# Relative position rows laid out on the host and loaded in one transfer; memory rows scaled ahead of the copy of the norm weights

### Which function is being tuned?

```python
def rmsnorm(x, g):
    xf = x.astype(jnp.float32)
    y = xf * lax.rsqrt(jnp.mean(xf * xf, axis=-1, keepdims=True) + EPS)
    return (y * g.astype(jnp.float32)).astype(x.dtype)

# neighbourhood attention, for one grid row r; rpb is (8 heads, 15, 31)
        dr = rs + jnp.arange(kr) - r + (NA_WIN_R - 1)
        bias = rpb[:, dr][:, :, bias_c]
        logits = logits + bias.transpose(0, 2, 1, 3)[None]

# memory attention, mem is (256, 1024)
    kv = rmsnorm(mem, g_mem) @ w_mem_kv

# the whole
        n = rmsnorm(h, g_mix[l])
        z = n @ w_in[l]
        ...
        h = h + merged @ w_out[l]
        h = h + expert_choice_ffn(rmsnorm(h, g_ffn[l]), ...)
    return rmsnorm(h, g_final)
```

### Which lines change?

The host lays out, for each of 128 partitions (a column c and a row r of the grid inside a tile), the eight bias rows of each head as one run of 248 numbers, shifted by c + 1 inside a pitch of 280. One transfer brings this into toep; the DRAM scratch, its zeroing, the 8 writes and the 16 reads are gone, and GpSimd reads toep with a stride of 31. The loads of the third and fourth weight block stand right behind that transfer. The transposition of the norm weights moves on TensorE behind the first transposition of memory rows, and the copy of the norm weights moves on VectorE behind the scaling of the memory rows.

```diff
-        toep = at("toep", [P, NA_HEADS, ROWS, TOEP_U], 96 * K)
+        toep = at("toep", [P, NA_HEADS, RPB_PITCH], 96 * K)
...
@@ sync
-            sp.wait_ge(rpb_zeroed, 16)
-            for r in range(ROWS):
-                src = bass.AP(tensor=ins["na_rpb"].tensor, offset=(WIN_R - 1 - r) * RPB_C,
-                              ap=[[RPB_R * RPB_C, NA_HEADS], [RPB_C, ROWS], [1, RPB_C]])
-                sp.dma_start(rpb_rows[r, :, RPB_PAD:RPB_PAD + RPB_C].rearrange("(h k) n -> h k n", h=NA_HEADS), src).then_inc(rpb_in, 16)
+            sp.dma_start(toep[:], ins["rpb_rows"]).then_inc(toep_in, 16)
             load_job(2)
-            sp.wait_ge(rpb_in, 16 * ROWS)
-            for c in range(COLS_PER_TILE):
-                src = bass.AP(tensor=rpb_rows.tensor, offset=RPB_PAD - 1 - c,
-                              ap=[[NA_HEADS * ROWS * RPB_PITCH, ROWS], [RPB_PITCH, NA_HEADS * ROWS], [1, TOEP_U]])
-                sp.dma_start(toep[ROWS * c:ROWS * (c + 1)].rearrange("p h k u -> p (h k) u"), src).then_inc(toep_in, 16)
-                if c == COLS_PER_TILE // 2 - 1:
-                    load_job(3)
+            load_job(3)
@@ gpsimd
-            pool.memset(rpb_zeros[:], 0.0).then_inc(zeros_ready, 1)
...
-                                 toep[:, :, :, u0:u0 + COLS_PER_TILE].rearrange("p h r c -> p h c r")).then_inc(pool_seq, 1)
+                                 toep[:, :, u0:u0 + RPB_RUN].rearrange("p h (r v) -> p h v r", v=RPB_C)[:, :, 0:COLS_PER_TILE]).then_inc(pool_seq, 1)
@@ scalar
-            act.wait_ge(zeros_ready, 1)
-            act.dma_start(rpb_rows.rearrange("a b n -> (a b n)").rearrange("(p n) -> p n", p=P), rpb_zeros[:]).then_inc(rpb_zeroed, 16)
@@ tensor
-            pe.wait_ge(gains_in, 80)
             pe.wait_ge(ident_ready, 1)
-            pe.transpose(TR[0][:, 0:GAIN_ROWS], gain_rows[:], ident[0:GAIN_ROWS, 0:GAIN_ROWS]).then_inc(gain_ps, 1)
...
                     last.then_inc(acc_done, 1)
+                    if args == (0,) and kind == "memT":
+                        pe.wait_ge(gains_in, 80)
+                        pe.transpose(TR[0][:, 0:GAIN_ROWS], gain_rows[:], ident[0:GAIN_ROWS, 0:GAIN_ROWS]).then_inc(gain_ps, 1)
@@ vector
-            dve.wait_ge(gain_ps, 1)
-            dve.tensor_copy(gain_t[:, 0:GAIN_ROWS], TR[0][:, 0:GAIN_ROWS]).then_inc(gain_ready, 1)
-            dve.wait_ge(gain_ready, 1)
...
                     scale_rows(st[1])
+                    if st[1] == "mem":
+                        dve.wait_ge(gain_ps, 1)
+                        dve.tensor_copy(gain_t[:, 0:GAIN_ROWS], TR[0][:, 0:GAIN_ROWS]).then_inc(gain_ready, 1)
+                        dve.wait_ge(gain_ready, 1)
@@ host
+def laid_out_bias(na_rpb):
+    rows = np.zeros((P, NA_HEADS, RPB_PITCH), na_rpb.dtype)
+    for p in range(P):
+        c, r = divmod(p, ROWS)
+        run = na_rpb[0, :, WIN_R - 1 - r:WIN_R - 1 - r + ROWS, :].reshape(NA_HEADS, RPB_RUN)
+        rows[p, :, c + 1:c + 1 + RPB_RUN] = run
+    return rows
```

More of the change, by code:

```diff
@@ L64 @@
 RPB_R, RPB_C = 2 * WIN_R - 1, 2 * WIN_C - 1
-TOEP_U = 3 * COLS_PER_TILE
-RPB_PITCH, RPB_PAD = 64, 16
-RPB_BUF = ROWS * NA_HEADS * ROWS * RPB_PITCH
+RPB_RUN = ROWS * RPB_C
+RPB_PITCH = 2 * COLS_PER_TILE + RPB_RUN
 SLOT_FIRST, SLOT_PREV, SLOT_MID, SLOT_NEXT, SLOT_LAST = range(5)
@@ L406, in build @@
         junk = at("junk", [P, D], 192 * K)
-        rpb_zeros = at("rpb_zeros", [P, RPB_BUF // P], 204 * K)
         rms_root = at("rms_root", [P, S], 154 * K)
@@ L485, in build @@
         ACC, SC, TR = bank[0:3], bank[3:6], bank[6:8]
-        rpb_rows = nc.dram_tensor("rpb_rows", (ROWS, NA_HEADS * ROWS, RPB_PITCH), F32, kind="Internal").ap()
         hn_rows = nc.dram_tensor("hn_rows", (S, D), F32, kind="Internal").ap()
@@ L491, in sem @@
             return ctx.enter_context(nc.semaphore(name))
-        gains_in, rpb_zeroed, rpb_in, toep_in = (sem(x) for x in ("gains_in", "rpb_zeroed", "rpb_in", "toep_in"))
+        gains_in, toep_in = (sem(x) for x in ("gains_in", "toep_in"))
         mem_in = [sem(f"mem_in{m}") for m in range(MB)]
@@ L498, in build @@
         w_hi_ready, w_lo_ready = sem("w_hi_ready"), sem("w_lo_ready")
-        const_ready, zeros_ready, ident_ready, table_ready, pool_seq = (sem(x) for x in ("const_ready", "zeros_ready", "ident_ready", "table_ready", "pool_seq"))
+        const_ready, ident_ready, table_ready, pool_seq = (sem(x) for x in ("const_ready", "ident_ready", "table_ready", "pool_seq"))
         gain_ps, gain_ready = sem("gain_ps"), sem("gain_ready")
@@ L719, in _ @@
                                pattern=[[-1, P]], channel_multiplier=1).then_inc(ident_ready, 1)
-            pool.wait_ge(toep_in, 16 * COLS_PER_TILE)
+            pool.wait_ge(toep_in, 16)
             seq = 1
@@ L1544 @@
     given = {name: np.ascontiguousarray(inputs[name]) for name in INPUTS}
+    given["rpb_rows"] = laid_out_bias(given.pop("na_rpb"))
     given.update(shape_constants())
```

### Where does the old version spend its time?

The page is one execution under the profiler, slowest core; times in us unless marked ns, Lnnn a source line. Parts: engine busy times, 40 slices in busy tenths (PEclk is TensorE's granted clock), DMA queues, the critical chain, the costliest instruction groups (busy, mean ns, idle before and its releaser), DMA issues.

```text
span 1148.4 us, 12804 instructions
## 1 busy us (share of the span) xinstructions
PE 986.1 (86%) x5077; PEld 599.1 (52%) x5077; DVE 450.0 (39%) x773; ACT 316.8 (28%) x579; POOL 42.0 (4%) x39
## 2 busy tenths in 40 slices
PE   4669999996899999999979269999896969889794
PEld 4558966763555888888879123333332323323231
DVE  3322377657676223344431713232322232323134
ACT  5232466554466323323322200110100101000002
POOL 0080000001000000000000000000000000000000
PEclk9889999999999999999989789999898989989898
DMA  9842120011110132332299659999999999999994
GB/s 236 91 139 92 56 92 15 26 40 55 58 53 1 38 110 76 108 110 74 74 300 408 247 215 409 409 409 409 410 409 409 410 409 410 409 410 409 410 409 166
DMA packets 102534, 258.99 MB, mean 226 GB/s; under 512 B 13821, under 2 KB 46490, under 8 KB 102490
## 3 DMA queue, kind: packets, MB, share of 16 engines
q1 hardware_dynamic: 101098, 253.92, 60.6%
q0 software_dynamic: 1152, 4.19, 1.0%
q10 hardware_dynamic: 240, 0.26, 0.1%
HBM read 254.04 MB, written 4.39 MB: 225 GB/s over the span
## 4 chain that ended last, share of the span: by engine, by line
PE 63%; DMA 13%; SPq 10%; DVE 9%; issue 3%; ACT 2%; DVEq 0%; ACTq 0%; POOLq 0%
PE bank L1213 13%; DMA down_w<-in_w_down 11%; PE bank L975 11%; PE bank L976 10%; PE bank L977 10%; PE bank L1237 8%; SPq L634 5%; SPq L628 2%; PE bank L1039 2%; PE bank L997 2%; PE bank L1194 2%; PE bank L1005 2%; DMA h_tok<-in_x 1%; SPq L621 1%; ACT w_hi L772 1%
## 5 line engine op out<-in xcount | busy, mean ns | idle before, releaser
L1213 PE MATMUL bank<-gu_w,xs_t 128*64 128x512 f32 x1024 | 229.8, 597 | 0.0
L1237 PE MATMUL bank<-down_w,hidden_t 128*64 128x512 f32 x512 | 124.7, 643 | 46.3 <-DMA down_w<-in_w_down 39.6
L1266 DVE TENSOR_TENSOR w_lo<-w_raw,w_hi 128x2048 fp32r<-128x2048 f32 (+4 forms) x68 | 94.2, 1389 | 159.4 <-ACT w_hi L772 159.3
L1213 PEld LDWEIGHTS bank<-gu_w,xs_t 128*64 128x64 f32 x1024 | 71.2, 137 | 140.1 <-issue 139.7
L975 PE MATMUL bank<-nt_hi,w_hi 128*128 128x512 f32 (+1 forms) x336 | 136.4, 406 | 3.6 <-DVE nt_lo L1393 1.9
L977 PE MATMUL bank<-nt_hi,w_lo 128*128 128x512 f32 (+1 forms) x336 | 131.4, 391 | 0.0
L976 PE MATMUL bank<-nt_lo,w_hi 128*128 128x512 f32 (+1 forms) x336 | 131.4, 391 | 0.0
L1237 PEld LDWEIGHTS bank<-down_w,hidden_t 128*64 128x64 f32 x512 | 38.1, 148 | 122.5 <-issue 76.0
L1483 DVE TENSOR_TENSOR h_tok<-bank,h_tok 128x512 f32<-128x512 f32 x128 | 79.2, 681 | 25.8 <-PE bank L1194 25.8
L772 ACT ACTIVATE w_hi<-w_raw 128x2048 fp32r<-128x2048 f32 (+4 forms) x68 | 79.5, 1175 | 24.5 <-DMA w_raw<-in_w_mem_kv 15.0
L1500 DVE SCALAR_TENSOR_TENSOR ye_lo<-bank,slot_gain,ye_hi 128x512 fp32r<-128x512 f32 x16 | 12.0, 751 | 182.3 <-ACT ye_hi L955 182.3
(11 more groups left out here) (229 smaller groups left out, 1403.4 us busy)
## 6 DMA issues: line engine op xcount, KB each, us to landing
gu_w<-in_w_gate SPq DMA_DIRECT2D x32, 2048.0 KB, 23.1
gu_w<-in_w_up SPq DMA_DIRECT2D x32, 2048.0 KB, 23.9
down_w<-in_w_down SPq DMA_DIRECT2D x31, 2048.0 KB, 16.7
w_raw<-in_w_in SPq DMA_DIRECT2D x22, 1024.0 KB, 5.2
w_raw<-in_w_mem_kv SPq DMA_DIRECT2D x4, 1024.0 KB, 8.9
w_raw<-in_w_out SPq DMA_DIRECT2D x4, 1024.0 KB, 9.5
x_tok<-in_x SPq DMA_DIRECT2D x4, 512.0 KB, 9.7
w_raw<-in_w_o_na SPq DMA_DIRECT2D x2, 1024.0 KB, 5.1
```

The lines of the kernel that those rows point to most:

```text
L1213: last = pe.matmul(bank[m][CAP * hf:CAP * hf + CAP, :], xs_t[:, 4 * c + k, rows], gu_w[i][2 * m + c][:, k, HALF * hf:HALF * hf + HALF], st ...
L1237: last = pe.matmul(bank[4][CAP * hf:CAP * hf + CAP, :], hidden_t[:, k, CAP * c:CAP * c + CAP], down_w[c][:, k, HALF * hf:HALF * hf + HALF] ...
L1266: dve.tensor_tensor(w_lo[j % 2][:, part], w_raw[j % 2][:, part], w_hi[j % 2][:, part].bitcast(F32), ALU.subtract).then_inc(w_lo_ready, end ...
```

### What were the times without the change?

| | |
|---|---|
| median of 3 runs | 1145.43 us (1143.93 to 1147.77) |
| span of the profiled execution | 1148.4 us |
| PE busy | 986.1 us (86%), 5077 matmuls |
| DVE, ACT, POOL busy | 450.0, 316.8, 42.0 us |
| DMA | 258.99 MB, 102534 packets, 13821 of them under 512 B |

### What did the forecast say?

The prediction took a late transfer, not TensorE, as the bound. Idle time of 18.8 us, less 3 us staying, plus 2.5 us from the clock and 0.5 us from earlier scaling, gave 18.8 us off: 1126.5 us, range 1120 to 1133 us.

### What happened to the run time?

New time over old: 0.9933, so faster.

| | before | changed |
|---|---|---|
| median of 7 runs each | 1146.80 us (1143.93 to 1149.91) | 1139.79 us (1137.15 to 1141.34) |
| ratio to before | | 0.9933, 95% interval 0.9912 to 0.9954 |
| span of the profiled execution | 1148.4 us | 1136.6 us |

A forecast was written before the change was run, and what follows sets the result against it.

The forecast's parts named there:

- TensorE was held by a late transfer, not by its own work: Between 35 and 75 us TensorE idles because the fourth and fifth weight blocks, queued behind small toep transfers, come late.
- TensorE's idle time of 18.8 us would shrink to about 3 us: Between 35 and 75 us, only about 3 us of idleness stays, for PSUM bank evacuation and GpSimd's moved table work.
- the work would run at the full clock and bring back 2.5 us: TensorE's work between 35 and 75 us runs at full clock instead of 0.74 to 0.83, saving about 2.5 us.
- scaling the memory rows first is worth 0.5 us: Scaling memory rows before the norm-weights wait starts the first matmuls about 0.8 us earlier; 0.5 us is counted.
- all that follows shifts with the start: Everything after the stretch waits for TensorE, directly or through its loads, so it shifts with it, to 1126.5 us.
- The forecast of 18.8 us: The whole kernel's predicted gain, from 1146.80 us before to 1126.5 us or thereabouts, counted as 18.8 us off.
- The way named for ending slower: Large transfer ahead of the third block makes splits slip, GpSimd's earlier copies slow VectorE: 1150 us; chance of slower 0.01.

### Why was the prediction right on the gain and wrong on its size?

Some names for this part: a block is a block of weights; w_hi is its rounded part, made by ScalarE (the split), and w_lo the rest, made by VectorE with a subtraction; x_tok are the token rows, scaled by VectorE in four instructions; q_na is the first product behind the four blocks of the memory branch. GpSimd's table work is five copies and six selects.

**The main cause of the measured outcome.** One transfer in place of 25 (24 small ones and the zeroing store) let the fourth and fifth weight block arrive in time, and that carries the gain. With the transfer alone, and the norm weights copied first as before, the kernel took 1139.90 us, beside 1139.15 us for the whole change and 1147.88 us for the kernel before, all on one chip. But the bias rows then arrived at 23.4 us instead of 59.0 us, and GpSimd at once began its five copies and six selects, in the stretch in which VectorE scales x_tok and makes w_lo of the third block. VectorE's scalings took 9.17 instead of 2.74 us, and TensorE waited 9.79 us for that w_lo. This gave back more than half of what the transfer can bring. With GpSimd's work held back until the sixth block's w_lo, and nothing else changed, the kernel took 1128.26 us (ratio 0.9823, 0.9804 to 0.9842), 10.9 us less than the changed kernel on the same chip.

**That TensorE was held by a late transfer, not by its own work: right.** The load of the fourth block moved from 33.70 to 25.0 us, and its split on ScalarE from 43.61 to 31.70 us. TensorE, ScalarE and VectorE wait for no transfer between 22 and 75 us. The load of the fifth block moved less than forecast, from 53.42 to 41.05 us where 33.5 us was expected, because it waits for w_lo of the third block; with the table work late it was issued at 32.76 us.

**That TensorE's idle time of 18.8 us would shrink to about 3 us: this step failed.** The prediction lumped the turns of the three PSUM banks and GpSimd's moved work into one term of 3 us, with no row behind that number. From the end of the second block to q_na, TensorE's waits came to 9.79 + 1.88 = 11.7 us. The bank turns did cost little: with the table work late, TensorE waited 1.76 us before the third block and then had no gap until a wait of 1.88 us before q_na. GpSimd's work made the wait for w_lo 9.79 us, 8.0 us more than with the table work late. The rows for a better number were there: one copy took 1.9 us in the kernel before, one scaling 0.75 us; if each of the four scalings waits for one copy they take 4 x (0.75 + 1.9) = 10.6 us, an estimate, and the trace shows 9.17.

**That the work would run at the full clock and bring back 2.5 us: this failed in part, with the step above.** From 55 to 75 us the granted clock was 1.00, where it had been 0.83. But the granted clock from 35 to 55 us was 0.74, as before: TensorE had been idle for 9.79 us ahead of that work. The first tile of the third block took 5.6 us, and 3.7 us in the kernel with the late table work, whose granted clock there was 1.00, so the lower of the two levels (1.2 GHz instead of 2.4 GHz, for part of the stretch) cost 1.8 us. The 8.0 and the 1.8 us are the whole of the 9.8 us by which the stretch from the first matmul to the first q_na block is longer after the change (41.9 us) than with the late table work (32.1 us).

**That scaling the memory rows first is worth 0.5 us: not shown, and the traces speak against it.** With the old order put back and the one transfer kept, the medians differ by 0.75 us and their intervals overlap. The first matmul does not set the start of the third block: that start follows the arrival of the second block. It came 20.61 us behind that block's split with the old order, and 20.51 and 20.59 us with the new one; and 12.35 us behind it both in the kernel before, with the old order, and in the kernel with the late table work, with the new one.

**That all that follows shifts with the start: right.** From the start of the first q_na block to the end, eight traces of five kernels took 1075.4 to 1078.5 us.

**What the one trace of before hid.** The prediction took the 18.8 us of idle time from one execution. In a second trace the two long waits came to 12.1 instead of 17.0 us, and the q_na blocks began 4.9 us earlier. So the spans of the first traces of the two kernels are 11.8 us apart, the medians only 7.0 us. The forecast of 18.8 us is near what the kernel with the late table work gained (1147.88 - 1128.26 = 19.6 us), so the cost of the small transfers was read about right; what was missed was the second half of the change's effect. The closeness of the two figures is in part luck: 3 us of idle time and 2.5 us of clock were both rough, and the idle time itself came from the trace with the longer waits.

**The way named for ending slower.** It had two halves: that GpSimd's earlier copies slow VectorE, and that the large transfer ahead of the third block makes the splits slip. GpSimd's copies do slow VectorE; the mechanism was named, and priced far too low in the sum. The large transfer ahead of the third block did no harm: ScalarE split that block at 28.10 us right behind its other work, and with the transfer in the same place and the table work late the third block began at 32.88 us, earlier than the 33.67 us of the kernel before.

**The rule behind it.** Each scaling came to 2.5 us by the median, 1.8 us over its own 0.75 us; each subtraction beside the selects came to 4.0 us, 1.7 us over its own 2.3 us. One copy of the changed kernel takes 2.12 us and one select 2.00 us with nothing beside them. So VectorE seems to wait out most of one GpSimd instruction per instruction of its own, whatever its own length. This is the price where both engines have work without a gap. In the kernel before, a single subtraction of VectorE met GpSimd's copies at 64.19 us and took 2.55 us, and the copy that began behind it took 4.14 us instead of 1.9 us: there GpSimd waited. The Trainium skill, page "SBUF — State Buffer", section "Who interferes with whom", says that GpSimd and VectorE share a pair of ports, that a `tensor_scalar` in a two-port mode takes this pair, and that the loser fully blocks. By that rule, the trace agrees. It also says that a VectorE instruction with two SBUF inputs contends with a GpSimd instruction that reads SBUF, and that one with at most one SBUF input outside those modes does not. The w_lo subtractions, with two such inputs, took 7.96 us for two beside the selects and 4.48 us without them. The subtractions that make nt_lo (the rest of the normed tokens), which read one operand from PSUM, took 1.41 us for two at 47.30 us, beside the selects, and 1.40 to 1.41 us in every other kernel here. Here too the trace agrees. That the scaling ran in the two-port mode is not shown by a run of its own.

### What carries over to other kernels?

When a change makes data arrive early, look at who starts on it at once, and what that work runs beside. Work that nobody needs for long, here a table that VectorE first reads at 116 us, is best started by a wait on a semaphore that marks the end of the crowded stretch, not by the arrival of its data; one line was worth 10.9 us. Where both have work without a gap, price an overlap of GpSimd and VectorE by up to one GpSimd instruction for each VectorE instruction, not by a share: here 1.7 to 1.8 us each. And take an idle time that is to be won from more than one execution.

### What did the runs show of the hardware?

GpSimd's instructions paid too. The copies took 2153, 2519 and 3539 ns (shortest, median, longest) beside VectorE's work. Part of that is not VectorE's doing: with the table work late, the same copies ran beside no VectorE work and took 0.2 us more than the 1885 and 1913 ns (shortest, median) of the kernel before, whose toep has another layout:

```profile
L710 POOL COPY table<-toep x5: 2111/2117/2153, 56.3 to 64.6; 128x1024 f32<-128x1024 f32 x5
```

The longest copy of the kernel before, 4142 ns, is the one that met a subtraction already under way:

```profile
64.19 2.55 DVE L1266 TENSOR_TENSOR w_lo<-w_raw,w_hi 128x2048 fp32r<-128x2048 f32 x1 [10.55 <-ACT w_hi L772]
```

```profile
L725 POOL COPY table<-toep x5: 1885/1913/4142, 59.0 to 68.6; 128x1024 f32<-128x1024 f32 x5
```

The nt_lo instructions ran beside GpSimd at no cost at all, 1.40 to 1.41 us for two in both cases.

SyncE's own issue of the toep transfers was dear: 10.83 us for eight of them in the kernel before, and 4.20 us for the one large transfer after the change, against 0.37 us for most of the weight loads:

```profile
L613 SPq DMA_DIRECT2D toep<-in_rpb_rows x1: 4201/4201/4201, 7.3 to 7.3; - x1
```

```profile
L600 SPq DMA_DIRECT2D w_raw<-in_w_in x12: 367/368/368, 41.0 to 173.7; - x12
L600 SPq DMA_DIRECT2D w_raw<-in_w_mem_kv x4: 372/404/597, 1.7 to 25.0; - x4
```

The small transfers thus held back a load behind them twice. By their issue: the fourth block's buffer was free at 25.6 us, when w_lo of the second block ended, and its load was issued at 33.70 us, 8.1 us later. And in the queue: that load took 9.8 us from issue to landing, and 5.0 us in the changed kernel, 4.8 us less.
